# Two attention layers worked head by head instead of by pairs of heads

## The chip, the cores and the metric

The kernel runs on one core of a Trainium2 chip. The metric is the device time of one execution in microseconds (us). Before the change it is 2283.36 us, the median of 3 runs (2282.79 to 2283.48).

## What is computed

A four-layer transformer over 256 latent tokens (width 1024), with 256 context tokens beside them. Layers 0 and 1 form the first block; each has three mixers (pooling, a gated spatial unit, attention), a merge by gates and a squared-ReLU MLP. Layers 2 and 3 form a second block, with an mLSTM mixer and with sliding-window attention. The change is in the attention of layers 0 and 1, which has 8 heads of width 64:

```python
def context_attention(q, k, v):
    s = jnp.einsum('bqhd,bkhd->bhqk', q, k).astype(jnp.float32) * (NA_HEAD_DIM ** -0.5)
    p = jax.nn.softmax(s, axis=-1).astype(v.dtype)
    return jnp.einsum('bhqk,bkhd->bqhd', p, v)

# neighbourhood_attention: per row of the grid, softmax over a window of latents with a bias,
# and over all context tokens, together
        s = jnp.concatenate([s_win.reshape(B, H, GRID_W, n_win), s_ctx], axis=-1)
        p = jax.nn.softmax(s, axis=-1).astype(v.dtype)
```

Latent queries (256) see 512 keys (256 latents, with a mask and bias that leave the window, and 256 context tokens). Context queries (256, in layer 0 alone) see the 256 context keys. Everything is float32.

## The kernel before

Activations are kept transposed: channels on the 128 partitions, tokens along the free dimension (latents in columns 0 to 255, context in 256 to 511). Weights stream from HBM through a ring of 4 slots. Each weight matrix is split into a rounded high part `w_h` (ScalarE, L1340) and a rest `w_l` (VectorE, L1747), activations likewise (`a_h`, `a_l`), and every dense product is three matmuls (`product`, L718 to L720).

The attention of layers 0 and 1 runs in the phase `mix`, and dense work is laid between its steps. There are 24 attention units in the program: 8 with context queries and 8 with latent queries in layer 0, 8 with latent queries in layer 1. Before the change a unit is a pair of heads and one tile of 128 queries: `unit_parts` gives pair `v // 2` and query tile `v % 2`. Head 2p lies in partitions 0 to 63 of chunk p of `qT`, `kT` and of the output, head 2p+1 in partitions 64 to 127.

For each unit i TensorE runs, in an order written out by hand (L1028 to L1034): `values(i - 1)`, `turn(i)`, `scores(i + 1)`, `dense(i + 1)`.

- `scores` (L958): two float32 matmuls, one for each head, over 64 partitions, with 128 queries as the stationary operand and 256 or 512 keys as the moving one. They read different halves of the partitions and write banks 4 and 5.
- `turn` (L967): transposes of the probabilities, 128x128 each, 2 or 4 for each bank.
- `values` (L981): for each tile of 128 keys and each head one float32 matmul with 64 stationary columns (`v_tm`) and 128 moving columns. Head a writes partitions 64a to 64a+63 of bank 7, columns 0 to 127.
- `dense`: gate projections with 24 matmuls for each output chunk, and now and then `branches`, the projections of pooling and gated unit.

A unit's softmax is on VectorE and ScalarE: `rowmax` (bias added to the scores at L2014, maximum L2016, sign L2017), `exps` on ScalarE (L1480), `inverse` (L2022, L2026: the probabilities are scaled), after which `turn` may start. The copies of the transposed probabilities (`probs_t`) are on ScalarE (L1491) for one half and VectorE (L2035) for the other, after which `values` may start. `out` on VectorE (L2044, L2045) rounds bank 7 into `m_h` and puts the rest into `m_l`; the next unit's `values` waits for it (`s_o`). GpSimd prepares the masked bias in two halves for each unit (`mask_bias`, L2442). After `mix` comes `post`, the remaining gates and the projection of the attention output (its rest is split at L2088).

Of the kernel before, what the change touches and what calls it, by code (L numbers as in the profile page):

```python
# [8 lines left out]
ALU = mybir.AluOpType  # L9
# [3 lines left out]
P = 128  # L13
D = 1024
KC = D // P
LAT = 256
CTX = 256
# [157 lines left out]
def build(nc, io):  # L175
    plan, bank_of, nth = make_plan()
    ctx = ExitStack()
    with ctx:
# [519 lines left out]
        def _(pe):  # L698
# [189 lines left out]
            for ph in plan:  # L888
# [61 lines left out]
                elif kind in ("mix", "post"):  # L950
                    n = len(ph["heads"])

                    def scores(i):

                        pair, qs, ks, tiles = unit_parts(ph, i)
                        for a in range(2):
                            rows = slice(HD * a, HD * a + HD)
                            mm = nc.tensor.matmul(PS[:, 4 + a, 0:P * len(tiles)], qT[rows, pair, qs], kT[rows, pair, ks],  # L958
                                                  start=True, stop=True)
                        mm.then_inc(s_sc, 1)  # L960

                    def turn(i):
                        x = ph["head"] + i
                        pe.wait_ge(s_prob, x + 1)
                        for a in range(2):
                            for k in range(len(unit_parts(ph, i)[3])):
                                mm = nc.tensor.transpose(PS[:, 6 - 3 * a, P * k:P * k + P],  # L967
                                                         scr[:, 0, a, P * k:P * k + P], ident[:, :])
# [341 lines left out]
        def _(act):  # L1310
# [75 lines left out]
            for ph in plan:  # L1386
# [81 lines left out]
                elif kind == "mix":  # L1468
# [4 lines left out]
                    def exps(i):  # L1473
                        x = ph["head"] + i
                        nk = P * len(unit_parts(ph, i)[3])
# [3 lines left out]
                        for a in range(2):  # L1479
                            ins = nc.scalar.activation(scr[:, 0, a, 0:nk], PS[:, 4 + a, 0:nk], ACT.Exp,  # L1480
                                                       bias=nmax[:, x % 2, a:a + 1],
                                                       accum_out=rsum[:, x % 2, a:a + 1])
                        ins.then_inc(s_exp, 1)

                    def probs_t(i):
                        x = ph["head"] + i
                        nk = P * len(unit_parts(ph, i)[3])
# [232 lines left out]
        def _(dve):  # L1720
# [225 lines left out]
            for ph in plan:  # L1946
# [54 lines left out]
                elif kind == "mix":  # L2001
# [4 lines left out]
                    def rowmax(i):  # L2006
                        x = ph["head"] + i
                        nk = P * len(unit_parts(ph, i)[3])
# [10 lines left out]
                    def inverse(i):  # L2019
# [3 lines left out]
                        nk = P * len(unit_parts(ph, i)[3])  # L2023
                        for a in range(2):
                            p_ = scr[:, 0, a, 0:nk]
                            ins = V.tensor_scalar(p_, p_, rinv[:, x % 2, a:a + 1], None, ALU.mult)  # L2026
                        ins.then_inc(s_prob, 1)

                    def probs_t(i):
                        x = ph["head"] + i  # L2030
                        nk = P * len(unit_parts(ph, i)[3])
# [296 lines left out]
        def _(pool):  # L2328
# [71 lines left out]
            for ph in plan:  # L2400
# [27 lines left out]
                elif kind == "mix":  # L2428
# [3 lines left out]
                    def mask_bias(i):  # L2432

                        pair, qt = (i - lat0) // 2, (i - lat0) % 2
                        if i >= lat0 + 2:
                            pool.wait_ge(s_nm, ph["head"] + i - 1)
                        c = slice(LAT * qt, LAT * qt + LAT)
                        for a in range(2):
# [172 lines left out]
```

## Time and profile before

| what | value |
|---|---|
| median of 3 runs | 2283.36 us |
| the profiled execution, its own time | 2282.79 us |
| its span, first to last instruction | 2281.0 us |
| TensorE matmuls busy | 2165.2 us, 95% |
| VectorE busy | 1635.8 us, 72% |
| ScalarE busy | 886.2 us, 39% |
| GpSimd busy | 690.7 us, 30% |
| chain that ended last: TensorE, VectorE | 78%, 12% |

The profile is of one execution. PE is TensorE's matmul, PEld its weight load, DVE VectorE, ACT ScalarE, POOL GpSimd. "L958" is line 958 of the kernel before. One float32 matmul appears as two records, each a pass over the moving columns with a weight load of its own; a transpose, and each of the three matmuls of a dense product, appears as one. The length of a matmul's record includes the time until its result is out, so records that follow each other overlap; the distance between starts is what a record costs the engine.

### The profile page before, as it was taken

The numbers are of one execution on the slowest core, as the hardware profiler recorded it, in microseconds if no ns is written. First come the engines' busy times: TensorE is split into PE (matmuls) and PEld (weight loads), VectorE is DVE, ScalarE is ACT, GpSimd is POOL, SyncE is SP. The second block draws the span as 40 slices with busy tenths as digits, with TensorE's granted clock in tenths as the row PEclk, the third lists the DMA queues.
The fourth block names the chain that finished last, engine by engine and source line by source line (L and its number), as shares of the span: only waits on it lengthen the run. The fifth ranks groups of instructions, "written<-read, shape, count | busy, mean of one in ns | idle before, by whom it ended". The sixth has DMA issues, their size and how long they took to land.

```text
span 2281.0 us, 31323 instructions
## 1 busy us (share of the span) xinstructions
PE 2165.2 (95%) x12512; PEld 1823.0 (80%) x12512; DVE 1635.8 (72%) x2368; ACT 886.2 (39%) x1345; POOL 690.7 (30%) x455
## 2 busy tenths in 40 slices
PE   6999999999999989998999889979999999999997
PEld 3887777788888778898988777757888887858997
DVE  6665667987677994867798876778877684685443
ACT  3323333222333342444444437633223333364453
POOL 0000210233344620203266333312333455213344
PEclk9999999999999999999999999989999999999999
DMA  9432234465655463354755542223665553614552
GB/s 321 141 102 74 65 103 157 129 199 172 206 180 188 162 200 102 122 176 147 232 185 176 175 139 65 75 77 124 207 200 169 202 181 78 141 38 133 182 185 74
DMA packets 268024, 341.14 MB, mean 150 GB/s; under 512 B 31056, under 2 KB 181464, under 8 KB 267624
## 3 DMA queue, kind: packets, MB, share of 16 engines
q1 hardware_dynamic: 266704, 334.92, 45.7%
q10 hardware_dynamic: 1176, 4.23, 0.6%
q8 instruction: 99, 1.62, 0.3%
q14 instruction: 45, 0.37, 0.0%
HBM read 338.04 MB, written 1.08 MB: 149 GB/s over the span
## 4 chain that ended last, share of the span: by engine, by line
PE 78%; DVE 12%; issue 3%; ACT 3%; POOL 2%; DMA 1%; SPq 0%; DVEq 0%; ACTq 0%; POOLq 0%
PE PS L718 22%; PE PS L720 21%; PE PS L719 21%; DVE bias L1777 4%; DVE w_l L1747 3%; PE PS L823 1%; PE PS L768 1%; PE PS L773 1%; PE PS L769 1%; PE PS L1141 1%; PE PS L958 1%; POOL a_l L2397 1%; DVE work L1877 1%; PE PS L967 1%; PE PS L981 1%
## 5 line engine op out<-in xcount | busy, mean ns | idle before, releaser
L718 PE MATMUL PS<-a_h,w_h 128*128 128x512 f32 (+1 forms) x2624 | 906.9, 346 | 21.0 <-DVE w_l L1747 11.8
L719 PE MATMUL PS<-a_l,w_h 128*128 128x512 f32 (+1 forms) x2624 | 895.0, 341 | 0.0
L720 PE MATMUL PS<-a_h,w_l 128*128 128x512 f32 (+1 forms) x2624 | 894.9, 341 | 0.0
L1747 DVE TENSOR_TENSOR w_l<-ring,w_h 128x1024 fp32r<-128x1024 f32 (+1 forms) x416 | 581.1, 1438 | 199.4 <-ACT w_h L1340 198.8
L1340 ACT ACTIVATE w_h<-ring 128x1024 fp32r<-128x1024 f32 (+1 forms) x416 | 409.0, 1033 | 536.9 <-PE PS L720 515.2
L718 PEld LDWEIGHTS PS<-a_h,w_h 128*128 128x128 f32 x2624 | 498.9, 190 | 108.2 <-issue 34.3
L720 PEld LDWEIGHTS PS<-a_h,w_l 128*128 128x128 f32 x2624 | 499.0, 190 | 56.4
L719 PEld LDWEIGHTS PS<-a_l,w_h 128*128 128x128 f32 x2624 | 499.4, 190 | 53.0
L1777 DVE SCALAR_TENSOR_TENSOR bias<-ring,silu,bias 128x512 f32<-128x512 f32 x504 | 430.0, 904 | 4.5 <-DMA ring<-in_w_mod 0.5
L2397 POOL TENSOR_TENSOR a_l<-hid,a_h 128x2048 fp32r<-128x2048 f32 (+1 forms) x60 | 231.3, 3855 | 233.4 <-ACT a_h L1364 233.4
L2412 POOL TENSOR_TENSOR hid<-hid 128x256 f32<-128x256 f32 (+1 forms) x128 | 156.8, 1226 | 417.1 <-ACT hid L1322 417.1
L1322 ACT ACTIVATE hid<-PS 128x512 f32<-128x512 f32 (+1 forms) x136 | 67.0, 497 | 352.8 <-PE PS L720 338.7
L1799 DVE TENSOR_REDUCE mod<-PS 128x4 f32<-128x512 f32 x76 | 49.5, 684 | 131.7 <-PE PS L823 131.5
L2442 POOL TENSOR_TENSOR bias<-windows,aux 128x256 f32<-128x256 f32 x32 | 29.4, 941 | 314.2 <-PE PS L823 167.6
L718 PE MATMUL PS<-m_h,w_h 128*128 128x512 f32 (+1 forms) x320 | 111.2, 348 | 13.2 <-DVE w_l L1747 8.5
L719 PE MATMUL PS<-m_l,w_h 128*128 128x512 f32 (+1 forms) x320 | 109.1, 341 | 0.0
L720 PE MATMUL PS<-m_h,w_l 128*128 128x512 f32 (+1 forms) x320 | 109.0, 341 | 0.0
L1322 ACT ACTIVATE big<-PS 128x256 f32<-128x256 f32 (+1 forms) x90 | 40.5, 463 | 174.1 <-PE PS L720 165.9
L718 PE MATMUL PS<-w_h,a_h 128*128 128x256 f32 x336 | 97.6, 291 | 2.2 <-DVE w_l L1747 2.2
L720 PE MATMUL PS<-w_h,a_l 128*128 128x256 f32 x336 | 95.3, 284 | 0.0
L719 PE MATMUL PS<-w_l,a_h 128*128 128x256 f32 x336 | 95.3, 284 | 0.0
L1364 ACT ACTIVATE a_h<-hid 128x2048 fp32r<-128x2048 f32 (+1 forms) x60 | 88.4, 1473 | 0.0
(221 smaller groups left out, 2569.8 us busy)
## 6 DMA issues: line engine op xcount, KB each, us to landing
ring<-in_w_ff SPq DMA_DIRECT2D x64, 1024.0 KB, 6.1
ring<-in_ffn_w SPq DMA_DIRECT2D x64, 1024.0 KB, 5.4
ring<-in_w_mod SPq DMA_DIRECT2D x48, 1024.0 KB, 5.2
ring<-in_ada_w SPq DMA_DIRECT2D x48, 1024.0 KB, 5.2
ring<-in_w_in SPq DMA_DIRECT2D x42, 1024.0 KB, 5.4
ring<-in_mlstm_w_in SPq DMA_DIRECT2D x12, 1024.0 KB, 7.2
ring<-in_w_o SPq DMA_DIRECT2D x8, 1024.0 KB, 5.3
ring<-in_w_attn_out SPq DMA_DIRECT2D x4, 1024.0 KB, 5.4
```

The source lines that it names most:

```text
L718: nc.tensor.matmul(out, stat[0], mov[0], start=start, stop=False, **kw)
L719: nc.tensor.matmul(out, stat[0], mov[1], start=False, stop=False, **kw)
L720: return nc.tensor.matmul(out, stat[1], mov[0], start=False, stop=stop, **kw)
L1322: nc.scalar.activation(out, PS[0:m, bank_of[u], src_cols], func, **kw).then_inc(s_free[bank_of[u]], 1)
L1340: nc.scalar.activation(w_h[:, n % 2, c], raw[:, c], ACT.Copy).then_inc(s_wh, 1)
L1364: nc.scalar.activation(hidden_pair(g)[0][:, :, 0:cols], hid[:, 4 * (g % 8):4 * (g % 8) + 4, 0:cols], ACT.Copy).then_inc(s_xh, 1)
L1747: V.tensor_tensor(w_l[:, n % 2, c], ring[:, split_raw[n] % SLOTS, c], w_h[:, n % 2, c].bitcast(F32), ALU.subtract).then_inc(s_wl, 1)
L1777: ins = V.scalar_tensor_tensor(out=out, in0=w[:, k, :], scalar=sc, in1=out, op0=ALU.mult, op1=ALU.add)
L1799: ins = V.tensor_reduce(sums[:, :, v], PS[:, 6 + v, :].rearrange("p (c n) -> p c n", n=P), AX_X, ALU.add)
L2397: nc.gpsimd.tensor_tensor(lo, hid[:, 4 * (g % 8):4 * (g % 8) + 4, 0:cols], hi.bitcast(F32), ALU.subtract).then_inc(s_xl, 1)
L2412: nc.gpsimd.tensor_tensor(x, x, x, ALU.mult).then_inc(s_ff, 1)
L2442: ins = nc.gpsimd.tensor_tensor(bias[:, a, c].rearrange("p (i c) -> p i c", i=4), shifted, aux[:, A_MASK + LAT * qt:A_MASK + LAT * qt + LA ...
```

## The change

A unit becomes one head with both of its query tiles, where it was two heads with one query tile each. `head_parts` takes the place of `unit_parts`. The number of units, the order of steps on every engine and all shapes of the softmax stay. What changes: both score matmuls of a unit read the same 64 partitions; `values` has one matmul for each key tile, with 256 moving columns (both query tiles), where it had two with 128; `out` covers 64 partitions by 256 columns, where it covered 128 by 128; `values` waits for the `out` of two units before, where it waited for that of the unit before, as the other half of the partitions is written. The functions on ScalarE and the two of VectorE that are left out below change only in how they compute their sizes.

```diff
@@ -531,12 +531,16 @@
-        def unit_parts(ph, i):
-
-            kind, v = ph["heads"][i]
-            pair, qt = v // 2, v % 2
-            c0, tiles = (0, range(0, 4)) if kind == "lat" else (LAT, range(2, 4))
-            return pair, slice(c0 + P * qt, c0 + P * qt + P), slice(c0, ALL), tiles
+        def head_parts(ph, i):
+
+            kind, hh = ph["heads"][i]
+            base, ch = HD * (hh % 2), hh // 2
+            if kind == "lat":
+                qs, ks, vs, nk = slice(0, LAT), slice(0, ALL), v_tm[:, 0:4, HD * hh:HD * hh + HD], ALL
+            else:
+                qs, ks, vs, nk = slice(LAT, ALL), slice(LAT, ALL), v_tm[:, 2:4, HD * hh:HD * hh + HD], CTX
+            out = [x[base:base + HD, 4 + ch, qs] for x in (m_h, m_l)]
+            return qT[base:base + HD, ch, qs], kT[base:base + HD, ch, ks], vs, base, nk, out
...
                     def scores(i):
-
-                        pair, qs, ks, tiles = unit_parts(ph, i)
-                        for a in range(2):
-                            rows = slice(HD * a, HD * a + HD)
-                            mm = nc.tensor.matmul(PS[:, 4 + a, 0:P * len(tiles)], qT[rows, pair, qs], kT[rows, pair, ks],
+                        q, k, _, _, nk, _ = head_parts(ph, i)
+                        for qt in range(2):
+                            mm = nc.tensor.matmul(PS[:, 4 + qt, 0:nk], q[:, P * qt:P * qt + P], k,
                                                   start=True, stop=True)
...
                     def values(i, head0):
                         x = head0 + i
-                        pair, _, _, tiles = unit_parts(ph, i)
+                        _, _, v, out_base, nk, _ = head_parts(ph, i)
                         pe.wait_ge(s_pta, x + 1)
                         pe.wait_ge(s_ptd, x + 1)
-                        if i >= 1:
-                            pe.wait_ge(s_o, x)
-                        for k, t in enumerate(tiles):
-                            for a in range(2):
-                                c = HD * (2 * pair + a)
-                                mm = nc.tensor.matmul(PS[HD * a:HD * a + HD, 7, 0:P], v_tm[:, t, c:c + HD],
-                                                      pt[:, 0, a, k, :], start=(k == 0), stop=(k == len(tiles) - 1),
-                                                      skip_group_check=True)
+                        if i >= 2:
+                            pe.wait_ge(s_o, x - 1)
+                        o = PS[out_base:out_base + HD, 7, 0:LAT]
+                        for k in range(nk // P):
+                            mm = nc.tensor.matmul(o, v[:, k, :], pt[:, 0, :, k, :],
+                                                  start=(k == 0), stop=(k == nk // P - 1))
                         mm.then_inc(s_pv, 1)
...
                     def rowmax(i):
                         x = ph["head"] + i
-                        nk = P * len(unit_parts(ph, i)[3])
+                        what, hh = ph["heads"][i]
+                        nk = head_parts(ph, i)[4]
                         S = PS[:, 4:6, :]
                         dve.wait_ge(s_sc, x + 1)
-                        if nk == ALL:
+                        if what == "lat":
                             dve.wait_ge(s_bias, nbias(ph, i - lat0) + 1)
-                            add = bias[:, :, LAT * (i % 2):LAT * (i % 2) + LAT]
+                            add = bias[:, hh % 2, :].rearrange("p (q n) -> p q n", q=2)
                             step(V.tensor_tensor(S[:, :, 0:LAT], S[:, :, 0:LAT], add, ALU.add))
...
                     def out(i):
                         x = ph["head"] + i
-                        pair, qs = unit_parts(ph, i)[:2]
+                        base, o = head_parts(ph, i)[3], head_parts(ph, i)[5]
                         dve.wait_ge(s_pv, x + 1)
-                        src = PS[:, 7, 0:P][:, ::-1]
-                        hi, lo = m_h[:, 4 + pair, qs], m_l[:, 4 + pair, qs]
+                        src = PS[base:base + HD, 7, 0:LAT].rearrange("p (q n) -> p q n", q=2)[:, :, ::-1]
+                        hi, lo = (y.rearrange("p (q n) -> p q n", q=2) for y in o)
                         step(V.tensor_copy(hi, src))
                         V.tensor_tensor(lo, src, hi.bitcast(F32), ALU.subtract).then_inc(s_o, 1)
...
                     def mask_bias(i):
-
-                        pair, qt = (i - lat0) // 2, (i - lat0) % 2
+                        hh = ph["heads"][i][1]
                         if i >= lat0 + 2:
                             pool.wait_ge(s_nm, ph["head"] + i - 1)
-                        c = slice(LAT * qt, LAT * qt + LAT)
-                        for a in range(2):
-                            window = windows[:, 2 * pair + a, :]
-                            shifted = bass.AP(window.tensor, window.offset + 2 * RPB_W * (1 - qt),
-                                              [list(window.ap[0]), [RPB_W, 4], [1, GRID]])
+                        win0 = windows[:, hh, :]
+                        for q in range(2):
+                            shifted = bass.AP(win0.tensor, win0.offset + 2 * RPB_W * (1 - q),
+                                              [list(win0.ap[0]), [RPB_W, 4], [1, GRID]])
+                            c = slice(LAT * q, LAT * q + LAT)
                             ins = nc.gpsimd.tensor_tensor(
-                                bias[:, a, c].rearrange("p (i c) -> p i c", i=4), shifted,
-                                aux[:, A_MASK + LAT * qt:A_MASK + LAT * qt + LAT].rearrange("p (i c) -> p i c", i=4), ALU.add)
+                                bias[:, hh % 2, c].rearrange("p (i c) -> p i c", i=4), shifted,
+                                aux[:, A_MASK + LAT * q:A_MASK + LAT * q + LAT].rearrange("p (i c) -> p i c", i=4), ALU.add)
                         ins.then_inc(s_bias, 1)
```

TensorE, layer 0, from the end of a latent unit's dense work to the start of the next: `values`, `turn`, `scores`. Before:

```order
960 L719 MATMUL PS<-a_l,w_h 128x512
961 L720 MATMUL PS<-a_h,w_l 128x512
962 L981 MATMUL PS<-work,big 64x128 x8
963 L967 MATMUL PS<-ident,work 128x128 x8
964 L958 MATMUL PS<-big 128x512 x2
965 L718 MATMUL PS<-a_h,w_h 128x512
```

The same place after the change:

```order
960 L723 MATMUL PS<-a_l,w_h 128x512
961 L724 MATMUL PS<-a_h,w_l 128x512
962 L983 MATMUL PS<-work,big 64x256 x4
963 L970 MATMUL PS<-ident,work 128x128 x8
964 L960 MATMUL PS<-big 128x512 x2
965 L722 MATMUL PS<-a_h,w_h 128x512
```

Eight matmuls of 64x128 become four of 64x256. The two score matmuls read alike in this listing, which names neither the partitions that a matmul reads nor those that it writes; there the change is from one matmul in each half to both in the same half.

VectorE, the same unit: the end of one unit's scaling, the attention output, the copy of the transposed probabilities and the next unit's bias. Before:

```order
219 L2026 TENSOR_SCALAR work<-work,rinv 128x512
220 L2044 CAST m_h<-PS 128x128 [waits pv_done]
221 L2045 TENSOR_TENSOR m_l<-PS,m_h 128x128 [waits dve_step]
222 L2035 COPY work<-PS 128x512 [waits pv_done,transposed]
223 L2014 TENSOR_TENSOR PS<-PS,bias 128x2x256 [waits bias_ready,scores_done]
```

After:

```order
219 L2028 TENSOR_SCALAR work<-work,rinv 128x512
220 L2046 CAST m_h<-PS 64x256 [waits pv_done]
221 L2047 TENSOR_TENSOR m_l<-PS,m_h 64x256 [waits dve_step]
222 L2037 COPY work<-PS 128x512 [waits pv_done,transposed]
223 L2016 TENSOR_TENSOR PS<-PS,bias 128x2x256 [waits bias_ready,scores_done]
```

The order stays; the two instructions of `out` have half the partitions and twice the columns.

## Rows read from the trace of the kernel before

**Rows 1.** The page: busy time, share of the span, instructions.

```profile
span 2281.0 us, 31323 instructions
PE 2165.2 (95%) x12512; PEld 1823.0 (80%) x12512; DVE 1635.8 (72%) x2368; ACT 886.2 (39%) x1345; POOL 690.7 (30%) x455
```

**Rows 2.** Engines by stretch, the attention of layer 0 and of layer 1.

```profile
core 0: us, PE busy (x) PEld busy (x) DVE busy (x) ACT busy (x) POOL busy (x), PEclk, DMA share, GB/s
167.80:330.80 163.00, 162.99 (x881) 122.90 (x880) 99.69 (x182) 59.49 (x126) 29.64 (x24) 1.00 0.25 79
906.20:995.90 89.70, 89.69 (x754) 79.85 (x753) 70.64 (x118) 44.68 (x86) 20.02 (x20) 1.00 0.41 128
```

**Rows 3.** Waits of the weight load, layer 0: total, times, longest.

```profile
engine line waited for: us in total, times, longest us
PEld PS L718 <- issue: 7.6, 14, 0.8
PEld PS L981 <- issue: 5.6, 16, 0.4
PEld PS L718 <- DVE w_l L1747: 1.1, 2, 0.8
```

**Rows 4.** Timeline of the weight load behind `scores`: start, length, [idle before].

```profile
239.04 0.19 PEld L718 LDWEIGHTS PS<-a_h,w_h 128*128 128x128 f32 x1 [0.76 <-DVE w_l L1747]
...
247.39 0.19 PEld L718 LDWEIGHTS PS<-a_h,w_h 128*128 128x128 f32 x1 [0.76 <-issue]
```

**Rows 5.** The chain that ended last, around units: start, length, what.

```profile
223.96 0.59 PE PS L981 x8
224.54 0.59 PE PS L967 x4
225.13 0.63 PE PS L958 x4
...
238.06 1.06 PE PS L958 x4
...
253.14 1.02 PE PS L981 x16
254.16 1.02 PE PS L967 x8
255.19 1.06 PE PS L958 x4
```

**Rows 6.** Timeline, layer 0: both heads' scores, four records.

```profile
246.34 1.13 PE L958 MATMUL PS<-big 64*128 64x512 f32 x4
```

**Rows 7.** Timeline, layer 2: one float32 matmul over 64 partitions, two records.

```profile
1436.56 1.12 PE L1141 MATMUL PS<-big 64*128 64x512 f32 x2
```

**Rows 8.** The chain in layer 3: values of two heads, 256 moving columns.

```profile
2008.20 1.88 PE PS L1259 x16
```

**Rows 9.** By line: duration in ns min/median/max, first and last start, forms.

```profile
L958 PE MATMUL PS<-big x96: 376/589/694, 167.8 to 977.7; 64*128 64x512 f32 x64, 64*128 64x256 f32 x32
L981 PEld LDWEIGHTS PS<-work,big x320: 132/137/138, 181.0 to 995.6; 128*64 128x64 f32 x160
L1259 PEld LDWEIGHTS PS<-big x64: 132/137/138, 2008.1 to 2054.5; 128*64 128x64 f32 x64
L958 PEld LDWEIGHTS PS<-big x96: 182/184/187, 167.8 to 977.3; 64*128 64x128 f32 x96
L1167 PEld LDWEIGHTS PS<-work,big x96: 186/190/193, 1363.8 to 1502.8; 128*128 128x128 f32 x96
```

**Rows 10.** Timeline, layer 2: four passes one after another.

```profile
1433.63 1.03 PE L1167 MATMUL PS<-work,big 128*128 128x256 f32 x4
```

**Rows 11.** By tile, `m_h` and `m_l`: VectorE's two steps in both shapes.

```profile
L2044 DVE CAST m_h<-PS x24: 276/291/292, 181.7 to 996.0; 128x128 fp32r<-128x128 f32 x24
L2045 DVE TENSOR_TENSOR m_l<-PS,m_h x24: 290/291/293, 182.0 to 996.3; 128x128 fp32r<-128x128 f32 x24
...
L2304 DVE CAST m_h<-PS x8: 417/418/424, 2003.5 to 2055.2; 128x256 fp32r<-128x256 f32 x8
L2305 DVE TENSOR_TENSOR m_l<-PS,m_h x8: 423/424/425, 2004.0 to 2055.6; 128x256 fp32r<-128x256 f32 x8
```

**Rows 12.** Timeline, first unit: last scaling on VectorE, then `turn`.

```profile
173.39 0.62 DVE L2026 TENSOR_SCALAR work<-work,rinv 128x256 f32<-128x256 f32 x2
...
174.16 0.30 PE L967 MATMUL PS<-ident,work 128*128 128x128 f32 x1
```

**Rows 13.** VectorE's waits, layer 0, and the weight load's in `post`.

```profile
DVE m_h L2044 <- PE PS L981: 20.1, 11, 3.4
...
PEld PS L718 <- DVE a_l L2088: 1.3, 1, 1.3
PEld PS L718 <- DVE m_l L2088: 1.2, 1, 1.2
```

More of the change, by code:

```diff
@@ L963, in turn @@
                         x = ph["head"] + i
+                        nk = head_parts(ph, i)[4]
                         pe.wait_ge(s_prob, x + 1)
-                        for a in range(2):
-                            for k in range(len(unit_parts(ph, i)[3])):
-                                mm = nc.tensor.transpose(PS[:, 6 - 3 * a, P * k:P * k + P],
-                                                         scr[:, 0, a, P * k:P * k + P], ident[:, :])
+                        for qt in range(2):
+                            for k in range(nk // P):
+                                mm = nc.tensor.transpose(PS[:, 6 - 3 * qt, P * k:P * k + P],
+                                                         scr[:, 0, qt, P * k:P * k + P], ident[:, :])
                         mm.then_inc(s_tr, 1)
@@ L972, in values @@
                         x = head0 + i
-                        pair, _, _, tiles = unit_parts(ph, i)
+                        _, _, v, out_base, nk, _ = head_parts(ph, i)
                         pe.wait_ge(s_pta, x + 1)
                         pe.wait_ge(s_ptd, x + 1)
-                        if i >= 1:
-                            pe.wait_ge(s_o, x)
-                        for k, t in enumerate(tiles):
-                            for a in range(2):
-                                c = HD * (2 * pair + a)
-                                mm = nc.tensor.matmul(PS[HD * a:HD * a + HD, 7, 0:P], v_tm[:, t, c:c + HD],
-                                                      pt[:, 0, a, k, :], start=(k == 0), stop=(k == len(tiles) - 1),
-                                                      skip_group_check=True)
+                        if i >= 2:
+                            pe.wait_ge(s_o, x - 1)
+                        o = PS[out_base:out_base + HD, 7, 0:LAT]
+                        for k in range(nk // P):
+                            mm = nc.tensor.matmul(o, v[:, k, :], pt[:, 0, :, k, :],
+                                                  start=(k == 0), stop=(k == nk // P - 1))
                         mm.then_inc(s_pv, 1)
@@ L1474, in exps @@
                         x = ph["head"] + i
-                        nk = P * len(unit_parts(ph, i)[3])
+                        nk = head_parts(ph, i)[4]
                         act.wait_ge(s_nm, x + 1)
@@ L1478, in exps @@
                             act.wait_ge(s_tr, x)
[L1479 to L1482, printed above, removed]
+                        for qt in range(2):
+                            ins = nc.scalar.activation(scr[:, 0, qt, 0:nk], PS[:, 4 + qt, 0:nk], ACT.Exp,
+                                                       bias=nmax[:, x % 2, qt:qt + 1],
+                                                       accum_out=rsum[:, x % 2, qt:qt + 1])
                         ins.then_inc(s_exp, 1)
@@ L1486, in probs_t @@
                         x = ph["head"] + i
-                        nk = P * len(unit_parts(ph, i)[3])
+                        nk = head_parts(ph, i)[4]
                         act.wait_ge(s_tr, x + 1)
@@ L2022, in inverse @@
                         step(V.reciprocal(rinv[:, x % 2, :], rsum[:, x % 2, :]))
[L2023 to L2026, printed above, removed]
+                        nk = head_parts(ph, i)[4]
+                        for qt in range(2):
+                            p_ = scr[:, 0, qt, 0:nk]
+                            ins = V.tensor_scalar(p_, p_, rinv[:, x % 2, qt:qt + 1], None, ALU.mult)
                         ins.then_inc(s_prob, 1)
@@ L2030, in probs_t @@
                         x = ph["head"] + i
-                        nk = P * len(unit_parts(ph, i)[3])
+                        nk = head_parts(ph, i)[4]
                         dve.wait_ge(s_tr, x + 1)
@@ L2432, in mask_bias @@
                     def mask_bias(i):
-                        pair, qt = (i - lat0) // 2, (i - lat0) % 2
+                        hh = ph["heads"][i][1]
                         if i >= lat0 + 2:
                             pool.wait_ge(s_nm, ph["head"] + i - 1)
-                        c = slice(LAT * qt, LAT * qt + LAT)
-                        for a in range(2):
-                            window = windows[:, 2 * pair + a, :]
-                            shifted = bass.AP(window.tensor, window.offset + 2 * RPB_W * (1 - qt),
-                                              [list(window.ap[0]), [RPB_W, 4], [1, GRID]])
+                        win0 = windows[:, hh, :]
[3 more added lines that the diff above has]
+                            c = slice(LAT * q, LAT * q + LAT)
                             ins = nc.gpsimd.tensor_tensor(
-                                bias[:, a, c].rearrange("p (i c) -> p i c", i=4), shifted,
-                                aux[:, A_MASK + LAT * qt:A_MASK + LAT * qt + LAT].rearrange("p (i c) -> p i c", i=4), ALU.add)
+                                bias[:, hh % 2, c].rearrange("p (i c) -> p i c", i=4), shifted,
+                                aux[:, A_MASK + LAT * q:A_MASK + LAT * q + LAT].rearrange("p (i c) -> p i c", i=4), ALU.add)
                         ins.then_inc(s_bias, 1)
```

2 lines of the change are left out of this document (1 added, 1 removed).

## The prediction, written before the changed kernel ran

> **What bounds the kernel now.** I read the page first: TensorE is busy for 2165 of 2281 us, no other engine for more than 72% [rows 1]. That is an average over stages, so the next view is the engines by stretch, for the two stretches that the change touches: from the first score matmul to the last values of each layer. In layer 0 (167.8 to 330.8) the matmuls are busy for 162.99 of 163.00 us, in layer 1 (906.2 to 995.9) for 89.69 of 89.70. VectorE is busy for 99.7 and 70.6 us there, ScalarE and GpSimd for less [rows 2]. The granted clock is 1.00 in both, the upper of the two levels (2.4 GHz).
>
> Busy matmul records overlap, since each includes the time until its result is out, so a full busy share could still hide waits. That is what the waits of the weight load are for: a weight load that starts late is a late matmul. All its idle time before attention and dense work is "issue" except 1.1 us put down to `w_l` [rows 3]. The timeline shows that this too is no wait: behind a latent unit's scores the load starts after 0.76 us of idleness whether `w_l` is named or only "issue" [rows 4]. It is the time for which the scores stream. So in these 252.7 us TensorE goes from one instruction to the next, and whatever is added to its stream is paid in full. The chain that ended last says the same: between the dense work it is made of `values`, `turn` and `scores` and nothing else [rows 5].
>
> **The scores.** By line there are 96 records: 64 with 512 columns and 32 with 256 [rows 9]. A unit has four (two matmuls of two passes), so that is 16 latent and 8 context units. The chain gives 1.06 us for a latent unit's scores and 0.63 for a context unit's [rows 5]. The question is what one matmul costs without its partner. The timeline of layer 2 has it: one matmul alone, with 64 partitions, 128 stationary and 512 moving columns, takes 1.12 us from its start until its result is out [rows 7]. Two of that shape, each in its own half of the partitions, take 1.13 us [rows 6]. So today the second head's scores are free: the two stream at the same time. After the change both read the same 64 partitions, and rows of the array that already pass one query tile's keys can't pass the other's, so they follow each other.
>
> What one more pass costs comes from the two sizes: 1.06 less 0.63 is 0.43 us for 256 more columns in each of two successive passes, so 0.215 us for 256 columns and 0.43 us for 512. A latent unit gets two more passes of 512 columns, 0.86 us; a context unit two of 256, 0.43 us. Together 16 x 0.86 + 8 x 0.43 = 17.2 us.
>
> **The values.** A latent unit has 16 records of 128 columns, eight passes in which the two heads stream side by side into different halves of the output partitions: 1.02 us [rows 5]. After the change there are four matmuls, so again eight passes, but with 256 columns and one head. The trace has no matmul with 64 stationary columns that runs alone. Its nearest row is in layer 3: 16 records, eight passes with two heads side by side and 256 columns, 1.88 us in the chain [rows 8]. If a pass alone takes as long as a pair, that is the new block, and 1.88 less 1.02 is 0.86 us. That is 0.1075 us for 128 columns, the same rate as above. A context unit has half as many passes: 4 x 0.1075 = 0.43 us. Together 16 x 0.86 + 8 x 0.43 = 17.2 us again. That there are half as many matmuls saves nothing, as they had been running two at a time.
>
> Bounds for this, since the lone pass is not shown. From below: 64 columns stream twice as fast when the other half is idle, a pass costs 0.108 us instead of 0.215, and the values cost what they do now. From above: without a partner in another part of the array, the load of the next weights no longer lies beside the streaming. A load is 0.137 us for 64 columns and 0.184 us for 128 [rows 9]. Seven loads in each of 16 latent units and three in each of 8 context units are 18.6 us for the values; two for each of the 24 units' added passes are 8.8 us for the scores; together 27.4 us more. I take the middle, no exposed load: in layer 2 four passes of 256 columns over the whole array take 1.03 us, of which the last is 0.38, so they start 0.217 us apart [rows 10], although each has a load of 0.190 us on the very rows and columns that are streaming [rows 9]. The load hides there without any second tile.
>
> The Trainium skill, "TensorE: Matmul & The Clock Gate", section on packing small matmuls, states that a weight load overlaps with a matmul in flight only when the row group differs. Taken at its word that is the upper bound here, about 2345 us. By its sentence on the background weight buffer, in the same section, the load is hidden as before and the sum stays; the four passes of layer 2 [rows 10] side with the buffer.
>
> **VectorE.** `out` goes from 128 x 128 to 64 x 256. It is shown in both widths: 0.291 and 0.291 us at 128 columns, 0.418 and 0.424 at 256 [rows 11]; that half of the partitions is idle gives nothing back that I count on. So 0.26 us more for each unit, 6.2 us in all. I cost it at nothing for the end of the program. In layer 0 VectorE waits for 20.1 us just before `out` [rows 13], and TensorE's next step that hangs on VectorE is `turn`, which comes after `values`, now 0.86 us longer. What would be late next is the scaling of the probabilities, whose shortest cover is in the first unit: it ends at 174.01 and `turn` starts at 174.16 [rows 12]. No `out` stands before that one, and every later unit's cover grows by the longer `values`. Without the cover it is at most the 6.2 us. In `post` TensorE waits twice for VectorE's rest of the attention output, 1.3 and 1.2 us [rows 13]; the last `out` ends 0.26 us later, which may reach that, at most 0.5 us over two layers.
>
> **Nothing for the rest.** `values` waited for the previous unit's `out` and now for the one before: no wait stood there [rows 3], so nothing is saved. GpSimd adds the same two halves of a bias for each unit. ScalarE's work, the ring of weights and the transposes are unchanged. DMA is at 25% and 41% in the two stretches [rows 2], and weights that may arrive earlier help nobody, as TensorE doesn't wait for them.
>
> **The sum.** 17.2 + 17.2 = 34.4 us on an execution whose own time is 2282.8 us: 2317.2. The median of the runs is 0.6 us higher, which would make it 2317.8. I say 2317.5 us, with a range of its own of 2312 to 2323.
>
> **The rivals.**
> - *The weight loads become visible* (the upper bound): 2317.2 + 27.4 = 2344.6 us. For it: the load of 64 columns, 0.137 us, is longer than today's 0.108 us from pass to pass (1.02 less 0.59 is 0.43 us for four passes [rows 5]), which works because two tiles take turns or because loads run ahead. Against it: rows 10. Chance 0.05.
> - *A lone pass with 64 stationary columns is cheaper*: the values cost nothing more, only the scores do, 2300 us. Against it: a pass of 512 columns over 64 rows shows no such discount [rows 6, 7]. Chance 0.05.
> - *VectorE becomes the bound of a unit*: all of its 6.2 us is added, 2323.4 us. Against it: 20.1 us of waiting at the very instruction that grows. Chance 0.05.
> - *Not slower: the softmax paces the units, not TensorE.* From the scores over bias, maximum, exponentials and scaling to `turn` a unit has its own latency, which TensorE covers with dense work. Were TensorE idle before `turn` by as much as is added to a unit, 1.72 us, the longer matmuls would fill that time and the kernel would stay at 2283 us; with a smaller wait it would gain back that much of it. For it: the cover is only 0.15 us in one unit. Against it: it is cover and not a wait, and the waits show no idle time to fill. Chance 0.03.
>
> **How the numbers follow.** The forecast has 0.82. The range of 2309 to 2325 us takes in its own range and the VectorE case, and leaves out the other three, 0.13, and a small part of the forecast. About 0.2% (5 us) is what a measurement of this kernel can tell from no change. Faster by over that: 0.01; within it: 0.03; slower: 0.96, all the other cases.
>
> **What would show it.** In the profile after: a latent unit's scores at 1.92 us in the chain and a context unit's at 1.06; values at 1.88 and 1.02; score records of one unit that start 0.43 us apart, not together; `turn` unchanged at 1.02; the stretch of layer 0 longer by 8 x 1.72 + 8 x 0.86 = 20.6 us, that of layer 1 by 13.8 us, with TensorE still full and everything between as long as before. VectorE's two steps at 0.42 us. Passes 0.35 us apart in the values would be the first rival, 0.11 us the second, new waits of `turn` the third, and a stretch that doesn't grow the fourth. A granted clock below 1.00 in the two stretches would make the prediction wrong in a way that none of the cases has.

## The result, and the profile after

The changed kernel takes 2317.72 us (median of 4 runs, 2316.32 to 2321.03), the kernel before 2283.07 us over the runs beside it. By the two medians that is 34.6 us slower. The ratio, which is not the quotient of these two medians, is 1.0157, with a 95% interval of 1.0144 to 1.0171. 2317.5 us was predicted, with a range of 2309 to 2325.

The two stretches in the changed kernel, from the first score matmul to the last values of each layer. Columns: stretch, its length, then the busy time of each engine with its instructions, granted clock, DMA share, GB/s. They answer to [rows 2]:

```profile
166.03:349.15 183.12, 183.12 (x786) 130.63 (x785) 103.64 (x183) 60.67 (x127) 29.58 (x24) 1.00 0.22 70
925.06:1028.24 103.18, 103.18 (x690) 84.14 (x689) 73.22 (x118) 45.95 (x87) 20.00 (x20) 1.00 0.36 115
```

Layer 0 went from 163.1 to 183.1 us and layer 1 from 89.8 to 103.2 (before measured by the same two instructions, first start and last end). That is 33.4 us in the two stretches, TensorE is as full as it was, and the clock is as high. The rest of the kernel differs by 0.9 us between the two profiled executions. This number should not be read: over the 12 kernels of this study, none of which changes anything there, the part between the layers is 572.5 to 575.9 us long and the part behind layer 1 1284.5 to 1288.5, while kernels with the same TensorE work in the two stretches agree in them to 0.2 us. So the experiments below are read by the length of the stretches first. It also means that a forecast that met the median to 0.2 us had luck: its 34.4 us were 1.0 us too many for the stretches, and the rest of the kernel, which moves by 2 to 3 us either way, made up for it.

The chain that ended last, at a context unit's and a latent unit's steps (start, length, what; L983 is `values`, L970 `turn`, L960 `scores`), the answer to [rows 5]:

```profile
173.30 1.06 PE PS L960 x4
...
249.94 1.01 PE PS L983 x4
250.95 1.02 PE PS L970 x8
251.97 1.91 PE PS L960 x4
...
259.59 1.87 PE PS L983 x8
```

A context unit's scores went from 0.63 to 1.06 us and its values from 0.59 to 1.01, a latent unit's scores from 1.06 to 1.91 and its values from 1.02 to 1.87. The transposes between them stayed at 1.02.

By line, `values` (duration in ns min/median/max, first and last start, forms):

```profile
L983 PEld LDWEIGHTS PS<-work,big x160: 132/137/137, 179.9 to 1027.7; 128*64 128x64 f32 x160
L983 PE MATMUL PS<-work,big x160: 379/379/431, 179.9 to 1027.9; 128*64 128x256 f32 x160
```

By tile, VectorE's two steps of `out`, and then VectorE's wait in front of them in layer 0 (total, times, longest):

```profile
L2046 DVE CAST m_h<-PS x24: 407/422/428, 181.1 to 1028.3; 64x256 fp32r<-64x256 f32 x24
L2047 DVE TENSOR_TENSOR m_l<-PS,m_h x24: 416/422/428, 181.5 to 1028.7; 64x256 fp32r<-64x256 f32 x24
```

```profile
DVE m_h L2046 <- PE PS L983: 37.7, 12, 8.8
```

The lone passes of 64 columns run as [rows 8] had it for pairs; half as many passes are listed as before, 160 for 320. VectorE's two steps are at 0.42 us as in [rows 11], and it waits longer in front of them than before, 37.7 us where it was 20.1 [rows 13].

How the scores' passes lie on TensorE is seen in the weight loads (start, length, [idle before]):

```profile
251.90 0.29 PEld L960 LDWEIGHTS PS<-big 64*128 64x128 f32 x2 [0.17 <-issue]
252.44 0.19 PEld L960 LDWEIGHTS PS<-big 64*128 64x128 f32 x1 [0.24 <-issue]
252.87 0.19 PEld L960 LDWEIGHTS PS<-big 64*128 64x128 f32 x1 [0.24 <-issue]
```

The last two loads are 0.43 us apart, the price of one pass of 512 columns, and each of them is done after 0.19 us, while the pass ahead of it on the same 64 rows still streams. No load of an added pass is visible, so the first rival falls. The first two loads and passes of the block are 0.53 us apart, as they were before the change, so that costs nothing new.

### The profile page after: what moved, and what is told of

It is laid out like the page before. It is cut to its first block, busy times and chain, and to the rows that moved or that the text cites. A ratio compares the mean times of both kernels' runs of the same rounds, so it can differ in the third digit from the quotient of the medians.

```text
span 2315.3 us, 31003 instructions
## 1 busy us (share of the span) xinstructions
PE 2198.8 (95%) x12352; PEld 1834.7 (79%) x12352; DVE 1646.6 (71%) x2368; ACT 886.8 (38%) x1345; POOL 686.7 (30%) x455
## 4 chain that ended last, share of the span: by engine, by line
PE 76%; DVE 15%; issue 3%; ACT 3%; POOL 2%; DMA 1%; SPq 0%; ACTq 0%; DVEq 0%; POOLq 0%
PE PS L722 21%; PE PS L724 20%; PE PS L723 20%; DVE bias L1778 5%; DVE w_l L1748 4%; PE PS L960 2%; PE PS L983 2%; DVE work L1878 1%; PE PS L827 1%; PE PS L1142 1%; PE PS L772 1%; DVE a_l L1888 1%; PE PS L777 1%; PE PS L970 1%; PE PS L773 1%
```

## The experiments

Stretches are layer 0 and layer 1 together, from first score matmul to last values; the kernel before has 252.9 us, the changed one 286.3. Times are medians; each ratio is to the kernel before, timed beside it on the same chip, and is not the quotient of two medians. The quarters and the kernel with scores three times have two runs each.

| kernel | stretches, us | time, us | ratio, 95% interval |
|---|---|---|---|
| values head by head | 260.8 | 2289.58 | 1.0031 (1.0022 to 1.0041) |
| one head, values side by side | 269.4 | 2301.20 | 1.0071 (1.0056 to 1.0086) |
| scores in halves, head by head | 253.1 | 2283.06 | 0.9999 (0.9990 to 1.0009) |
| scores in halves, in turns | 252.9 | 2284.65 | 0.9999 (0.9990 to 1.0008) |
| one head, `out` copied twice | 286.3 | 2316.57 | 1.0148 (1.0131 to 1.0164) |
| one head, old wait | 286.3 | 2316.53 | 1.0149 (1.0135 to 1.0163) |
| scores in quarters, head by head | 269.0 | 2299.02 | 1.0074 (1.0052 to 1.0096) |
| scores three times, head by head | 306.4 | 2336.36 | 1.0229 (1.0208 to 1.0249) |
| transposes beside the dense work | 248.4 | 2277.19 | 0.9974 (0.9965 to 0.9983) |
| the same in the changed kernel | 282.2 | 2312.02 | 1.0125 (1.0108 to 1.0142) |

### Which part costs what: only the scores one after another

In the changed kernel:

```diff
-                        if i >= 2:
-                            pe.wait_ge(s_o, x - 1)
-                        o = PS[out_base:out_base + HD, 7, 0:LAT]
+                        if i >= 1:
+                            pe.wait_ge(s_o, x)
                         for k in range(nk // P):
-                            mm = nc.tensor.matmul(o, v[:, k, :], pt[:, 0, :, k, :],
-                                                  start=(k == 0), stop=(k == nk // P - 1))
+                            for qt in range(2):
+                                mm = nc.tensor.matmul(PS[HD * qt:HD * qt + HD, 7, 0:P], v[:, k, :], pt[:, 0, qt, k, :],
+                                                      start=(k == 0), stop=(k == nk // P - 1), skip_group_check=True)
```

> The changed kernel (units of one head), with its values brought side by side again: the two query tiles go to different halves of the output partitions, 128 columns each, and the wait for the previous unit's output is back. This leaves the attention output of the second query tile in the wrong partitions, so part of the output is not computed. Only the scores stay one after another. Theory A (the two terms of the sum stand by themselves, 17.2 us each): 17.2 us faster than the changed kernel, about 2300.5 us; scores 1.91 us and values 1.02 us in a latent unit. Rival (a single block dominates, for instance all of the loss sits in the scores): 2317 or 2283 us.

Measured: the stretches are 269.4 us, 16.9 less than in the changed kernel and 16.5 more than before. The whole takes 2301.2 us. Here the same work of one head, cut into two query tiles that write different halves of the partitions, stands at the old price in the chain, while the scores keep the new one:

```profile
240.50 0.59 PE PS L983 x8
241.09 0.59 PE PS L970 x4
241.68 1.91 PE PS L960 x4
...
258.48 1.02 PE PS L983 x16
```

The two terms are separate and of the same size, as theory A had it. That the values are of one head does not matter: they are as fast as those of two heads where matmuls close to each other write different halves. The number of matmuls changes here together with the halves; that it costs nothing by itself is seen for the scores, in the halves below.

### Must the partner be the next matmul? Values head by head

In the kernel before, the two loops of `values` change places:

```diff
-                        for k, t in enumerate(tiles):
-                            for a in range(2):
+                        for a in range(2):
+                            for k, t in enumerate(tiles):
```

> The kernel before, with only the order of the matmuls inside `values` changed: all key tiles of the first head, then all of the second, instead of the two heads in turns. Same matmuls, same count, same result; scores stay side by side. Theory A (what counts is that two neighbouring matmuls lie in different halves of the array): the halves now follow each other, a latent unit's values go from 1.02 to about 1.8 to 1.9 us, a context unit's from 0.59 to 1.0, so the kernel takes 15 to 17 us more, about 2299 us. Theory B (loads visible when the next matmul is in the same half): a pass of 128 columns takes its load of 0.137 us and not 0.108, a latent unit's values take about 2.35 us, the kernel 25 to 27 us more. Theory C (TensorE pulls the second head's matmuls ahead as far as it needs): nothing changes, 2283 us.

Measured: 7.9 us more in the stretches, 0.31% in the whole. None of the three theories gives that. The chain shows a context unit's values unchanged and a latent unit's half way:

```profile
236.21 0.59 PE PS L981 x8
...
252.48 1.51 PE PS L981 x16
```

The timeline of the matmuls up to 252.89, and then up to 252.92, counts how many have started by then:

```profile
252.41 0.65 PE L981 MATMUL PS<-work,big 128*64 128x128 f32 x4
...
252.41 0.82 PE L981 MATMUL PS<-work,big 128*64 128x128 f32 x6
```

Four passes start one by one, in 0.49 us, and then two within 0.03 us: the fifth pass of the first head, and with it the first of the second head, which is the ninth in the program. The length of the records says the same. The first pass of a head has a longer record than the others, 0.32 us and not 0.27: in the kernel before, where the two heads start together, the first two records of every unit's values, and in the changed kernel, with one head, the first alone (0.43 us and not 0.38). Here it is the first and the sixth to start in each of the 16 latent units, so the sixth is the second head's. By line, the four records that run between 252.90 and 252.95, with the long one among them (ns, min/median/max, first and last start):

```profile
L981 PE MATMUL PS<-work,big x4: 272/273/323, 252.7 to 252.9; 128*64 128x128 f32 x4
```

A context unit has four passes for each head, and there the fifth, the second head's first, runs beside the first. From this came theory D: TensorE reaches four passes ahead for one of the other half. (The ninth starts 5 ns after the fifth, so what it overtakes are three passes, the sixth to the eighth; "ahead of at most four passes" in the expectations counts the one that it joins.)

### The same on the scores' side, with halves and quarters

In the kernel before each score matmul is cut by key columns, here into halves (the kernel "in turns" has the order (0, 0), (1, 0), (0, 1), (1, 1)):

```diff
-                        for a in range(2):
+                        w = P * len(tiles) // 2
+                        for a, hf in ((0, 0), (0, 1), (1, 0), (1, 1)):
                             rows = slice(HD * a, HD * a + HD)
-                            mm = nc.tensor.matmul(PS[:, 4 + a, 0:P * len(tiles)], qT[rows, pair, qs], kT[rows, pair, ks],
-                                                  start=True, stop=True)
+                            cols_ = slice(w * hf, w * hf + w)
+                            mm = nc.tensor.matmul(PS[:, 4 + a, cols_], qT[rows, pair, qs],
+                                                  kT[rows, pair, ks][:, cols_], start=True, stop=True,
+                                                  skip_group_check=True)
```

> The kernel before with each score matmul cut into two halves of its key columns, in the order head 0, head 0, head 1, head 1. Same columns in all, twice as many matmuls. Theory A (only neighbouring matmuls of different halves overlap): first half of head 0, then its second half beside the first of head 1, then the second of head 1, or all four one after another: a latent unit's scores go from 1.06 to between 1.5 and 1.9 us, a context unit's from 0.63 to between 0.85 and 1.06, the kernel takes 9 to 17 us more, 2292 to 2300 us. Theory C (TensorE pulls later matmuls ahead across several): within 2 us of the next kernel.

> The same cut of the score matmuls, in the order head 0, head 1, head 0, head 1: the control for the kernel that goes head by head. Theory A: side by side as before, two more weight loads each that hide behind the streaming, so within 2 us of the kernel before, 2283 to 2285 us. Theory B (a load on a half that is streaming is visible): two more visible loads of 0.184 us for each of 24 units, 8.8 us more, 2292 us.

Measured: both are as fast as the kernel before. With halves each head has four passes, and the order makes no difference; theory A in its narrow form, neighbours only, falls, and so does B: twice as many loads cost nothing. In the timeline of the head-by-head kernel two passes have started 0.03 us into a latent unit's scores:

```profile
246.47 0.49 PE L960 MATMUL PS<-big 64*128 64x256 f32 x2
```

With quarters each head has eight:

> The kernel before with each score matmul cut into four quarters of its key columns, the first head's four before the second head's four: eight passes of 128 columns for each head in a latent unit (of 64 columns in a context unit). With the values in that order the second head's first pass began beside the first head's fifth, and with scores cut in halves (four passes for each head) it began beside the first. Theory D (TensorE takes a pass of the other half ahead of at most four passes): again beside the fifth, four or five passes of 0.108 us alone, a latent unit's scores 1.5 us instead of 1.06. Theory C (with scores it reaches as far as it needs): 1.06 us.

Measured: a latent unit's scores take 1.64 us in the chain instead of 1.06, the stretches 16.1 us more. The timeline up to 252.56 has four passes, and the one up to 252.58 six:

```profile
252.02 0.71 PE L960 MATMUL PS<-big 64*128 64x128 f32 x4
...
252.02 0.93 PE L960 MATMUL PS<-big 64*128 64x128 f32 x6
```

So again the ninth pass of the program starts beside the fifth. The block is 0.14 us longer than expected. A head's first and second start are 0.214 us apart here, for the first head (252.02 and 252.24) and for the second (252.58 and 252.79), where the other passes are 0.112 us apart, not 0.108. In the uncut block the heads start together, so the longer first step is paid once; here it is paid twice, 0.10 us more, and the rest is the 0.004 us of the others. A load that nothing hides would explain the longer step, but that isn't shown.

### Passes or time? Scores three times

```diff
-                        for a in range(2):
+                        for a in (0, 0, 0, 1, 1, 1):
```

> The kernel before with each head's score matmul issued three times, the first head's three before the second head's: six passes of 512 columns (0.43 us each) for each head in a latent unit. It tells whether TensorE's reach to the other half is a number of passes or a stretch of time; with passes of 128 columns the second head began beside the fifth pass both times, 0.49 and 0.55 us after the first. Theory D (at most four passes ahead): the second head begins beside the third pass of the first, two passes alone at the start and two at the end: eight slots of 0.43 us, a latent unit's scores about 3.6 us. Theory E (a reach of half a microsecond): the second head begins later, about 4.7 to 5.3 us. Theory C (no limit): six slots, 2.8 us.

Measured: 3.74 us for a latent unit's scores, 53.5 us more in the stretches. The chain:

```profile
259.76 3.74 PE PS L958 x12
```

The timeline up to 260.60 and up to 260.70:

```profile
259.69 1.12 PE L958 MATMUL PS<-big 64*128 64x512 f32 x2
...
259.69 1.66 PE L958 MATMUL PS<-big 64*128 64x512 f32 x4
```

Two passes alone, then the third together with the seventh of the program, nearly 1 us after the first (the first and the fourth record to start are the long ones here, 0.69 us for 0.59). Before, the partner came after 0.49 and 0.55 us, but beside the fifth pass; now it comes after 0.97 us, beside the third. In all the cases it is the fourth pass after the one that it joins. The reach is a number of passes and not a time, and theory D holds in five arrangements; in the two with four passes for each head a longer reach would have given the same. As all these passes are float32, two for each matmul, four passes and two matmuls can't be told apart, and other types were not tried.

### The steps that were costed at nothing

In the changed kernel, one more copy in `out`; and, apart from that, the wait of before:

```diff
                         step(V.tensor_copy(hi, src))
+                        step(V.tensor_copy(hi, src))
```

```diff
-                        if i >= 2:
-                            pe.wait_ge(s_o, x - 1)
+                        if i >= 1:
+                            pe.wait_ge(s_o, x)
```

> The changed kernel with one more copy of 64x256 on VectorE in each unit's `out` (the rounding is done twice into the same place), 0.42 us for each of 24 units, 10 us of VectorE's time in all. My step: VectorE's longer `out` lies beside TensorE's work, so the time stays that of the changed kernel within 2 us, about 2317 us, with TensorE's stretches still full. Rival (VectorE paces a unit): up to 10 us more, 2327 us, and then a part of the 34 us of the change is its longer `out` too.

> The changed kernel with the wait of before in `values`: it waits for the previous unit's `out` instead of the one before that. My step: no wait stood there, so nothing changes, 2317 us. Rival (the looser wait gave something back, and the loss would have been larger without it): over 2320 us.

Measured: the stretches are those of the changed kernel to the tenth of a microsecond in both. With the second copy the engines by stretch read

```profile
166.62:349.75 183.13, 183.13 (x786) 130.63 (x785) 109.45 (x198) 60.57 (x127) 29.57 (x24) 1.00 0.22 70
925.54:1028.72 103.18, 103.18 (x690) 84.14 (x689) 76.14 (x125) 45.95 (x87) 19.99 (x20) 1.00 0.36 115
```

VectorE is busy for 8.7 us more than in the changed kernel, and the length moves by 0.01. VectorE's part in the loss is nothing, and the looser wait is worth nothing. The third rival falls.

### A version that beats both: transposes beside the dense work

The rows of before held a hint that the prediction did not use. The last unit of each layer has dense work behind its transposes, and from start to start they took 0.85 us there, where scores follow 1.02 (254.09 to 255.11):

```profile
317.85 1.09 PE L967 MATMUL PS<-ident,work 128*128 128x128 f32 x8
318.70 0.48 PE L718 MATMUL PS<-a_h,w_h 128*128 128x512 f32 x1
```

The first dense matmul behind the scores stands at 0.43 us in the chain, every other at 0.23. I read this as some 0.2 us for each change of the array's shape (64 columns for `values`, 64 rows for `scores`, the whole for the rest). A unit has four. In the kernel before, with the scores ahead of the transposes:

```diff
                             if i >= 1:
                                 values(i - 1, ph["head"])
-                            turn(i)
                             if i + 1 < n:
+                                pe.wait_ge(s_exp, ph["head"] + i + 1)
                                 scores(i + 1)
-                                dense(i + 1)
+                            turn(i)
+                            if i + 1 < n:
+                                dense(i + 1)
...
-                        probs_t(i)
                         if i + 1 < n:
                             rowmax(i + 1)
+                        probs_t(i)
```

> The kernel before with scores(i + 1) ahead of turn(i) on TensorE (with a wait for the exponentials of unit i, as the scores overwrite their banks), and on VectorE the next unit's maximum ahead of the copy of the transposed probabilities. The transposes then stand beside the dense work, both with the whole array, and each unit has three changes of the array's shape instead of four. In the profile of before the last unit's transposes, which dense work follows, take 0.85 us, the others 1.02. Theory: 0.17 us for each of 22 units, 3.7 us faster, about 2279.5 us. Rival: the time is only moved to the step behind the scores, no difference. Second rival: the exponentials of the next unit, which wait for the transposes, come too late for the next turn, some us slower with waits of `turn` in the profile.

Measured: 2277.19 us, ratio 0.9974 (0.9965 to 0.9983), faster than before by 5.9 us (3.9 to 8.0). The stretches give 4.5 us of it. In the chain there is no 0.43 any more behind the transposes, and the transposes stand at 1.02 as before:

```profile
251.41 1.02 PE PS L981 x16
252.43 1.06 PE PS L958 x4
253.49 1.02 PE PS L967 x8
254.51 0.24 PE PS L718
```

The chain goes by the ends of the records, and it has the saving at the first dense matmul, 0.20 us for each of 22 units, 4.4 us. From start to start the same saving is at the transposes, 0.85 us (253.42 to 254.27) where it was 1.02, as expected, with 0.02 us more at the first dense matmul. The chain had shown 1.02 for the last unit of before too, so 0.85 and 1.02 may only be compared within one of the two ways of counting. That an order with one change of shape fewer is faster by 0.20 us for each unit is shown. What each of the four changes costs by itself, and that it is the shape and not some other thing about these neighbours, is my reading and not shown.

> The changed kernel (units of one head) with the same move of the transposes beside the dense work as in the kernel that was faster than before. Theory: the two are independent, since one is the price of two heads that no longer stream together and the other that of a change between half and whole array; as much faster than the changed kernel as the other was than the kernel before, 5 to 6 us, about 2311.5 us. Rival (the longer scores already hid that): 2317 us.

Measured: 282.2 us in the stretches, 4.2 less than in the changed kernel, and 2312.0 us in the whole. The two effects are independent to 0.3 us; the changed kernel still loses 34 us against the one with the same order of steps.

## Why the prediction came out right, and where it missed

*TensorE is the bound in both stretches, and every added pass is paid.* Right but for the start of each layer (below): 33.4 us in the stretches, TensorE full, clock 1.00.

*Scores: 16 x 0.86 + 8 x 0.43 = 17.2 us, a second head that had been free.* 0.85 and 0.43 in the chain. The kernel with only this part has 16.5 us in its stretches.

*Values: 17.2 us, on the assumption that a lone pass of 64 columns costs what a pair does.* 0.85 and 0.42; bringing the values side by side again gave back 16.9 us. The assumption had no row of its own before and was the one that could have halved the term; the case of cheaper lone passes falls with 1.87 us for eight of them. The Trainium skill's rule that a load overlaps only with matmuls of another row group ("TensorE: Matmul & The Clock Gate", packing small matmuls) does not hold here: the loads of one score pass, 0.19 us, lie under the previous pass on the same rows, and the passes stay 0.43 us apart.

*The cover of 0.15 us in the first unit, a cover and not a wait.* This step was wrong, by 0.3 us in all. The timeline of the weight load in layer 0, the kernel before:

```profile
174.13 0.31 PEld L967 LDWEIGHTS PS<-ident,work 128*128 128x128 f32 x3 [0.40 <-issue]
```

and the changed kernel:

```profile
172.47 0.48 PEld L970 LDWEIGHTS PS<-ident,work 128*128 128x128 f32 x3
```

Before, the load starts after 0.40 us of idleness (0.18 in layer 1); after, it runs on from the dense work without a gap. The distance between VectorE's end and the start of `turn` was 0.15 us in both layers before (174.01 to 174.16 and 913.10 to 913.24); after, it is 0.44 and 0.84 us (172.26 to 172.70 and 931.99 to 932.83), and `turn` starts 0.23 us behind the last dense matmul's start where it was 0.40 (layer 1: 0.12 for 0.28). So TensorE had been waiting, and the 0.15 us was not cover; that it is the way of the signal is the likely reading. The longer scores filled the wait, so that layer 0 and layer 1 each grew by about 0.16 us less at that place. It is the fourth rival's mechanism, real in 2 of 24 units. Of what else is missing from 34.4 to 33.4, 0.4 us is rounding (0.85 for 0.86, 0.42 for 0.43); 0.3 us stays unassigned.

*VectorE's longer `out` costs nothing.* Right, and so it stays with 0.68 us more for each unit instead of 0.26. *In `post` up to 0.5 us.* The two waits there are the same as before:

```profile
PEld PS L722 <- DVE a_l L2090: 1.3, 1, 1.3
PEld PS L722 <- DVE m_l L2090: 1.2, 1, 1.2
```

*What the prediction took for granted and did not say*: that a partner must be the next matmul. It didn't matter for this change, which leaves no matmul of the other half within reach, but as a rule it is wrong.

## What to carry to other kernels

Where a matmul uses half of the rows or half of the columns, its real price depends on whether one for the other half stands close behind it (here, at most four passes): look for starts a few ns apart in pairs, and compare the block with that of a lone one of the same shape. A change that regroups the loops may keep every shape and every count and still double the price, and a listing of the instructions does not show it. Order the steps so that the array changes shape as seldom as possible, as one change fewer was worth 0.2 us here, and check whether an engine whose start is 0.15 us behind its releaser had been waiting, as it had here.

## What the runs showed that was not expected

TensorE doesn't start these matmuls strictly in the order of the program. It started a pass for the other half of the array together with the pass four places in front of it, ahead of the three between them: with 4 passes of a head in a row nothing was lost (253.1 us for 252.9), with 8 of 128 columns half of the overlap was lost (1.51 and 1.64 us for 1.02 and 1.06), and with 6 of 512 columns the partner joined the third pass, 0.97 us after the first. The Trainium skill, in the same section of "TensorE: Matmul & The Clock Gate", has matmuls start and end in strict program order; here the starts didn't. A record does not say which head it belongs to, so this is shown by the counts of starts, which leave no room for a sixth pass of the same half 5 ns behind its fifth, and by the longer record of each head's first pass.

And the time of a whole execution hides small things that its stretches show: the two stretches repeated to 0.2 us from kernel to kernel while the rest, which was the same code, moved by over 3 us.
